# Output projections finished token tile by token tile, with residual and norm behind each tile

**Trace summary.** The page is one execution under the profiler, slowest core; times in us unless marked ns, Lnnn a source line. Parts: engine busy times, 40 slices in busy tenths (PEclk is TensorE's granted clock), DMA queues, the critical chain, the costliest instruction groups (busy, mean ns, idle before and its releaser), DMA issues.

```text
span 981.8 us, 15311 instructions
## 1 busy us (share of the span) xinstructions
PE 896.2 (91%) x5704; PEld 678.3 (69%) x5704; DVE 470.8 (48%) x844; ACT 412.3 (42%) x889; POOL 38.3 (4%) x73
## 2 busy tenths in 40 slices
PE   2899999989979999898895999999989999898995
PEld 1576666767757777655684788888867887665784
DVE  0542333212167777455625824243356566466824
ACT  3421112102166766456536622142246666456623
POOL 0000000000000000121002000000000000110002
PEclk9899999989999999999898899999999999999898
DMA  9845655465510111497224122524201021487422
GB/s 337 336 149 183 229 203 174 153 252 178 171 45 23 43 65 44 142 342 261 94 85 147 34 94 69 194 83 153 83 25 44 25 84 44 158 294 232 178 82 107
DMA packets 71723, 138.47 MB, mean 141 GB/s; under 512 B 4592, under 2 KB 22256, under 8 KB 71536
## 3 DMA queue, kind: packets, MB, share of 16 engines
q1 hardware_dynamic: 68976, 127.15, 38.0%
q0 software_dynamic: 2688, 10.49, 2.8%
HBM read 121.37 MB, written 16.25 MB: 140 GB/s over the span
## 4 chain that ended last, share of the span: by engine, by line
PE 83%; ACT 4%; DVE 4%; DMA 4%; issue 3%; SPq 1%; POOL 0%; DVEq 0%; ACTq 0%
PE bank L1499 19%; PE bank L1501 18%; PE bank L1500 18%; PE bank L1558 3%; PE bank L1540 3%; PE bank L1798 2%; PE bank L1662 2%; PE bank L1712 2%; PE bank L1673 2%; PE bank L1681 2%; PE bank L1814 2%; PE bank L1723 1%; DMA subs<-in_subln_b 1%; PE bank L1513 1%; PE bank L1761 1%
## 5 line engine op out<-in xcount | busy, mean ns | idle before, releaser
L1499 PE MATMUL bank<-w_parts,h_parts 128*128 128x512 f32 x640 | 257.7, 403 | 7.3 <-DVE h_parts L1080 3.7
L1501 PE MATMUL bank<-w_parts,h_parts 128*128 128x512 f32 x640 | 251.7, 393 | 0.0
L1500 PE MATMUL bank<-w_parts,h_parts 128*128 128x512 f32 x640 | 251.4, 393 | 0.0
L687 ACT ACTIVATE w_parts<-arena 128x1024 fp32r<-128x1024 f32 x64 | 67.4, 1054 | 213.0 <-PE bank L1501 198.8
L1499 PEld LDWEIGHTS bank<-w_parts,h_parts 128*128 128x128 f32 x640 | 121.6, 190 | 44.6 <-issue 14.1
L1074 DVE TENSOR_TENSOR w_parts<-arena,w_parts 128x1024 fp32r<-128x1024 f32 x64 | 78.2, 1222 | 130.3 <-ACT w_parts L687 129.8
L1501 PEld LDWEIGHTS bank<-w_parts,h_parts 128*128 128x128 f32 x640 | 121.3, 190 | 26.4
L1500 PEld LDWEIGHTS bank<-w_parts,h_parts 128*128 128x128 f32 x640 | 121.7, 190 | 23.7
L1499 PE MATMUL bank<-h_parts,w_parts 128*128 128x320 f32 x256 | 90.0, 352 | 1.5 <-ACT arena L777 0.8
L1501 PE MATMUL bank<-h_parts,w_parts 128*128 128x320 f32 x256 | 79.4, 310 | 0.0
L1500 PE MATMUL bank<-h_parts,w_parts 128*128 128x320 f32 x256 | 79.2, 309 | 0.0
(11 more groups left out here) (157 smaller groups left out, 1160.5 us busy)
## 6 DMA issues: line engine op xcount, KB each, us to landing
arena<-in_w_in_a SPq DMA_DIRECT2D x32, 512.0 KB, 5.7
arena<-in_mod_w_b SPq DMA_DIRECT2D x24, 512.0 KB, 4.8
arena<-in_mod_w_a SPq DMA_DIRECT2D x4, 2048.0 KB, 15.8
arena<-in_mod_w_kv SPq DMA_DIRECT2D x16, 512.0 KB, 5.2
arena<-in_cache_a_k SPq DMA_DIRECT2D x8, 1024.0 KB, 6.5
arena<-in_cache_a_v SPq DMA_DIRECT2D x8, 1024.0 KB, 5.7
arena<-in_w_kv_b SPq DMA_DIRECT2D x16, 512.0 KB, 3.7
arena<-in_w_in_b SPq DMA_DIRECT2D x16, 512.0 KB, 3.7
```

The source lines that it names most:

```text
L687: nc.scalar.activation(whl[:, n % 2, 0, :], wraw[n % 2], ACT.Copy).then_inc(s_whi, 1)
L1499: mm(out, ah, wh, start=start, stop=False)
L1500: mm(out, ah, wl, start=False, stop=False)
L1501: return mm(out, al, wh, start=False, stop=stop)
```

**Timings so far.**

| what | value |
|---|---|
| time, median of 3 runs | 985.95 us (985.11 to 986.8) |
| profiled execution, its time | 983.55 us |
| its span | 981.8 us |
| TensorE busy | 896.2 us (91%) |
| VectorE busy | 470.8 us (48%) |
| ScalarE busy | 412.3 us (42%) |
| GpSimd busy | 38.3 us (4%) |
| granted TensorE clock, mean | 0.97 |
| chain that ended last | TensorE 83%, ScalarE 4%, VectorE 4%, DMA 4%, issue 3% |

**Computes.**

```python
y = jnp.dot(o.reshape(b, t, SB_WIDTH) * jax.nn.silu(g), p['w_out_a'][i])
x = x + gate[:, None, :] * _rmsnorm(y, p['ln_post_a'][i])
...
kv_shift, kv_scale = jnp.split(_adaln(c, p['mod_w_kv'], p['mod_b_kv']), 2, axis=-1)
h = _rmsnorm(x, p['ln_kv']) * (1.0 + kv_scale[:, None, :]) + kv_shift[:, None, :]
kb, vb = jnp.split(jnp.dot(h, p['w_kv_b']), 2, axis=-1)
...
h = _rmsnorm(x, p['ln_pre_b'][j]) * (1.0 + scale[:, None, :]) + shift[:, None, :]
q, g = jnp.split(jnp.dot(h, p['w_in_b'][j]), [DA_QK_WIDTH], axis=-1)
...
y = jnp.dot(o.reshape(b, t, DA_WIDTH) * jax.nn.silu(g), p['w_out_b'][j])
x = x + gate[:, None, :] * _rmsnorm(y, p['ln_post_b'][j])
```

**Modification.** In the second chunk of each output projection the last four k-tiles, instead of two, run token tile by token tile. The residual of a tile is one operation of VectorE over all 1024 columns; ScalarE's scaling and GpSimd's addition are gone. After layer one, the sum of squares, the root and the normalising of tile t-1 are placed between the operations of tile t. The first weight slot of chunk 8 is split inside that sequence. The stage "xb" starts with the prompt's first group, then the samples' group; four groups instead of five are transposed ahead of chunk 8, and the others are spread over its k-tiles 1 to 5 instead of 0 to 2. A new semaphore lets ScalarE split the K/V part once the samples' half is there.

```diff
@@ -283,14 +283,14 @@
-        NORM_DVE, NORM_ACT = (4, 0, 2), (1, 3)
+        NORM_DVE, NORM_ACT, NORM_DVE_B = (4, 0, 2), (1, 3), (0, 2, 4)
...
         s_rot = sem("rotated")
-        s_yv, s_ysr, s_yr, s_ys, s_x2, s_x2p, s_xr, s_xs = (sem(n) for n in (
-            "y_variance", "y_sqrt", "y_rstd", "y_scaled", "x_updated_dve", "x_updated_pool", "x_back", "x_spilled"))
+        s_yv, s_ysr, s_yr, s_x2, s_xr, s_xs, s_skv = (sem(n) for n in (
+            "y_variance", "y_sqrt", "y_rstd", "x_updated", "x_back", "x_spilled", "samples_kv"))
         s_gact, s_gate = sem("gate_silu"), sem("gated")
...
@@ -339,11 +339,12 @@
 
         ALL = [("s", 0), ("s", 1)] + [("p", k) for k in range(KT)]
         MIXED = [("s", 0)] + [("p", k) for k in range(4)] + [("s", 1)] + [("p", k) for k in range(4, KT)]
+        MIXED_B = [("p", 0), ("s", 0), ("p", 1), ("p", 2), ("p", 3), ("s", 1)] + [("p", k) for k in range(4, KT)]
         HALVES = [[("s", j)] + [("p", 4 * j + k) for k in range(4)] for j in range(2)]
 
         STAGES = [("xa", MIXED, (6, 7, 6, 7, 6, 6, 7, 6, 7, 6)), ("ka", ALL, (6,)),
                   ("q1a", HALVES[0], (6,)), ("q2a", HALVES[1], (4, 5, 6)),
-                  ("xb", MIXED, (5, 6, 7)), ("kb", ALL, (5, 6, 7)),
+                  ("xb", MIXED_B, (5, 6, 7)), ("kb", ALL, (5, 6, 7)),
                   ("q1b", HALVES[0], (5, 6, 7)), ("q2b", HALVES[1], (4, 5, 6, 7)),
                   ("og", ALL[2:] + ALL[:2], (5, 6, 7))]
         tr_of, uses = {}, []
...
@@ -384,7 +385,7 @@
         beside = {}
         for k, idx in ((0, 4), (1, 5), (4, 7), (4, 8), (5, 9)):
             beside.setdefault((A0, k), []).append(("xa", idx))
-        for k, idx in ((0, 5), (0, 6), (1, 7), (2, 8), (2, 9)):
+        for k, idx in ((1, 4), (2, 5), (2, 6), (3, 7), (4, 8), (5, 9)):
             beside.setdefault((B0, k), []).append(("xb", idx))
         for k, idx in ((0, 4), (0, 5), (1, 6), (1, 7), (3, 8), (3, 9)):
             beside.setdefault((YB, k), []).append(("og", idx))
...
@@ -401,10 +402,13 @@
 
         def split_ready(eng, name, k):
 
-            if name in ("xa", "kv"):
-                st = "xa" if name == "xa" else "xb"
-                wait_group_read(eng, st, ("p", k))
-                wait_group_read(eng, st, ("s", k // 4))
+            if name == "xa":
+                wait_group_read(eng, "xa", ("p", k))
+                wait_group_read(eng, "xa", ("s", k // 4))
+            elif name == "kv":
+                n = next(n for n, g in tr_of["xb"] if g == ("p", k))
+                eng.wait_ge(s_trA, tr_done(n, "act"))
+                eng.wait_ge(s_skv, k // 4 + 1)
             elif name == "ya":
                 eng.wait_ge(s_gate, k + 1)
             elif name == "b":
...
@@ -420,7 +424,7 @@
 
             if stage == "xa":
                 return {2: (0,), 3: (1,), 4: (2, 3), 6: (4,), 7: (5,), 8: (6,), 9: (7,)}.get(idx, ())
-            return {2: (0,), 3: (1,), 4: (2,), 5: (3,), 7: (4,), 8: (5,), 9: (6, 7)}.get(idx, ())
+            return {1: (0,), 2: (1,), 3: (2,), 4: (3,), 6: (4,), 7: (5,), 8: (6,), 9: (7,)}.get(idx, ())
 
         tr_out = {"ka": kT, "q1a": qT, "kb": kbT, "q1b": qbT}
 
...
@@ -629,15 +631,6 @@
             with pool.Fori(0, NSEQ // 2) as it:
                 for b in range(2):
                     stage_new(it * 2 + b, b, kT, qT, ktc, qb, c_q, c_z)
-            def residual(layer):
-
-                pool.wait_ge(s_xr, 32 + 16 * layer)
-                for t in range(TT):
-                    pool.wait_ge(s_ys, layer * TT + t + 1)
-                    nc.gpsimd.tensor_tensor(x[:, t, 0:NC], x[:, t, 0:NC], ysb[:, t, 0:NC], ALU.add).then_inc(s_x2p, 1)
-                pool.wait_ge(s_x2p, (layer + 1) * TT)
-
-            residual(0)
 
             pool.wait_ge(s_rot, 1)
             store("bk", kbn, 9)
...
@@ -695,29 +689,54 @@
                 act.wait_ge(s_yv, layer * TT + t + 1)
                 nc.scalar.activation(yvar[:, 2, t:t + 1], yvar[:, 1, t:t + 1], ACT.Sqrt).then_inc(s_ysr, 1)
 
-            def y_scale(layer, t):
-
-                act.wait_ge(s_yr, layer * TT + t + 1)
-                act.wait_ge(s_pjV, freed[(YA, YB)[layer], t][1][1])
-                nc.scalar.activation(ysb[:, t, 0:NC], ysb[:, t, 0:NC], ACT.Copy, scale=yvar[:, 0, t:t + 1]).then_inc(s_ys, 1)
+            def y_square(ci, t):
+
+                act.wait_ge(s_pj, TT * ci + t + 1)
+                act.wait_ge(s_pjA, freed[ci, t][0][1] - 1)
+                nc.scalar.activation(junk[t % 2], ps[t][:, :], ACT.Square, scale=D ** -0.5,
+                                     accum_out=ysq[:, chunks[ci][2], t:t + 1]).then_inc(s_pjA, 1)
+
+            def y_end(layer):
+
+                def x_square(t):
+                    act.wait_ge(s_x2, t + 1)
+                    square_sum(xh2, TT + t, t)
+
+                def x_root(t):
+                    act.wait_ge(s_var, t + 2)
+                    nc.scalar.activation(ss[:, TT + t:TT + t + 1], ss[:, TT + t:TT + t + 1], ACT.Sqrt).then_inc(s_sqrt, 1)
+
+                def x_normed(t):
+                    if t in NORM_ACT:
+                        act.wait_ge(s_rstd, t + 2)
+                        normed(xh2, TT + t, t)
+
+                for t in range(TT):
+                    y_square((YA, YB)[layer] + 1, t)
+                    if layer == 0 and t:
+                        x_square(t - 1)
+                    y_root(layer, t)
+                    if layer == 0 and t:
+                        x_root(t - 1)
+                        x_normed(t - 1)
+                if layer == 0:
+                    w_high(SL * B0)
+                    x_square(NT)
+                    x_root(NT)
 
             def read(ci):
 
                 kind, c = chunks[ci][0], chunks[ci][2]
+                if kind[0] == "y":
+                    if c == 1:
+                        return y_end(int(ci >= YB))
+                    for t in range(TT):
+                        y_square(ci, t)
+                    return
                 for t in range(TT):
                     for e, v_ in freed[ci, t]:
-                        if e != "act":
-                            continue
-                        act.wait_ge(s_pj, TT * ci + t + 1)
-                        if kind[0] == "y":
-                            act.wait_ge(s_pjA, v_ - 1)
-                            nc.scalar.activation(junk[t % 2], ps[t][:, :], ACT.Square, scale=D ** -0.5,
-                                                 accum_out=ysq[:, c, t:t + 1]).then_inc(s_pjA, 1)
-                            if c == 1 and t:
-                                y_root(int(ci >= YB), t - 1)
-                                if t > 1:
-                                    y_scale(int(ci >= YB), t - 2)
-                        else:
+                        if e == "act":
+                            act.wait_ge(s_pj, TT * ci + t + 1)
                             nc.scalar.activation(dst_of[kind][:, t, NC * (c % 2):NC * (c % 2 + 1)], ps[t][:, :],
                                                  ACT.Copy).then_inc(s_pjA, 1)
 
...
@@ -870,16 +891,11 @@
                 silu(k)
                 h_high("ya", k - 1)
             h_high("ya", KT - 1)
-            stream(YA, B0, split=2, ahead=1)
-
-            y_root(0, NT)
-            y_scale(0, NT - 1)
-            y_scale(0, NT)
-            square_sums(1, xh2, lambda t: (act.wait_ge(s_x2, t + 1), act.wait_ge(s_x2p, t + 1)))
+            stream(YA, B0, split=2)
             w_high(SL * B0 + 1)
             modulate("xb", "kv", hkv32, 2)
             act.wait_ge(s_xs, 16 * TT)
-            stream(B0, YB, 2)
+            stream(B0, YB, 3)
 
 
             act.wait_ge(s_stored["bk"], 32)
...
@@ -1085,37 +1098,53 @@
                 nc.vector.tensor_scalar(yvar[:, 1, t:t + 1], ysq[:, 0, t:t + 1], ysq[:, 1, t:t + 1], EPS, ALU.add, ALU.add)\
                     .then_inc(s_yv, 1)
 
-            def residual(layer, t):
-
-                dve.wait_ge(s_ysr, layer * TT + t + 1)
-                nc.vector.reciprocal(yvar[:, 0, t:t + 1], yvar[:, 2, t:t + 1]).then_inc(s_yr, 1)
-                dve.wait_ge(s_yr, layer * TT + t + 1)
-                dve.wait_ge(s_xr, 32 + 16 * layer)
-                dve.wait_ge(s_pjV, freed[(YA, YB)[layer] + 1, t][1][1])
-                nc.vector.scalar_tensor_tensor(x[:, t, NC:D], ysb[:, t, NC:D], yvar[:, 0, t:t + 1], x[:, t, NC:D],
-                                               ALU.mult, ALU.add).then_inc(s_x2, 1)
+            def y_gated(ci, t):
+
+                c = chunks[ci][2]
+                dve.wait_ge(s_pjA, freed[ci, t][0][1])
+                if c == 1:
+                    y_variance(int(ci >= YB), t)
+                gate = G[int(ci >= YB)][:, int(t == NT), NC * c:NC * (c + 1)]
+                nc.vector.tensor_tensor(ysb[:, t, NC * c:NC * (c + 1)], ps[t][:, :], gate, ALU.mult).then_inc(s_pjV, 1)
+
+            def y_end(layer):
+
+                for t in range(TT):
+                    y_gated((YA, YB)[layer] + 1, t)
+                    if layer == 0 and t:
```

(137 more changed lines are left out.)

**After the run.**

| | before | changed |
|---|---|---|
| median, 20 runs each | 983.77 us (979.6 to 986.8) | 980.69 us (973.79 to 982.99) |
| profiled execution, its time | 983.55 us | 975.6 us |
| its span | 981.8 us | 973.8 us |
| TensorE / VectorE / ScalarE / GpSimd busy | 896.2 / 470.8 / 412.3 / 38.3 us | 895.3 / 474.1 / 407.8 / 24.0 us |

A forecast was written before the change was run, and what follows sets the result against it. The prediction took TensorE to bound the kernel nearly everywhere except between the layers and at the end. Gains of 3.2 and 2.7 us summed to 5.9, from 985.95 to 980.0 us, 8 times in 10 between 976.8 and 983.2.

The forecast's parts named there:

- The end: End of the kernel, after TensorE's last work: 2.7 us gained, last residual ending near 976.0 in place of 978.66.
- the last tile: At the kernel's end: the last token tile is ready 1.0 us later, at 973.0.
- the same store: At the kernel's end: the store behind the last residual is unchanged.
- The stall ahead of a chunk's fourth weight slot: In both second chunks: slot ready 2.33 us after one comes free, two steps take 1.30, TensorE stalls about 1.0 us.
- That the stalls are worth it: Both second chunks: despite stalls of about 1.0 us each, 3.2 us gained between the layers and 2.7 at the end.
- The rounds of ScalarE and VectorE: Between the layers: sum of squares, residual and four small operations with handovers take about 3.5 us per tile.
- five tiles from 522 end near 536: Between the layers: five tiles' rounds end near 536, the samples' norm near 540, chunk 8 starts near 543.7.
- Chunk 8 started 5.31 us earlier: Between the layers: chunk 8 was forecast to start near 543.7 in place of 548.19, 4.5 us earlier.
- The extra transposes: Inside chunk 8: three more transpose groups at 0.35 to 0.5 us each give back 1.3 us.
- that leaves 3.2 us: Between the layers: chunk 8's start 4.5 us earlier, less 1.3 for extra transposes, leaves a 3.2 us gain.

**Why the prediction was right in its direction and too large in its size.**

The prediction was 5.9 us faster, 980.0 from 985.95: 3.2 between the layers and 2.7 at the end. Measured are 3.3 us (ratio 0.9966, from 0.9949 to 0.9982). That the median, 980.69 us, lies so near the 980.0 is luck: the forecast gain was 2.6 us too large, and the kernel before measured 983.77 us over 20 runs in place of the 985.95 that the sum began with.

The main cause of the gain is the end of the kernel: the last four k-tiles run tile by tile, so that each tile's residual is done before the next tile comes, and VectorE alone does it, without GpSimd's late additions. The end is 2.62 us shorter; with two k-tiles per tile in place of four it was only 0.92 shorter, so the order of the steps makes 1.70 of it. The 0.92 is what the new residual, by VectorE alone and behind its own tile, gives with the old order; no run takes that apart further. With the end alone changed, the kernel was 2.4 us faster than before (0.9976, from 0.996 to 0.9991), and its end 2.50 us shorter. The rest, 0.83 us, comes from between the layers, that is ahead of and in chunk 8, the first projection that needs the new x.

- **The end, predicted at 2.7 us: right.** It measured 2.62. Its parts were nearly right: the last tile was to be ready 1.0 us later and was 1.42 later, the round behind it took a little less than predicted, and the same store follows the last residual: 3.04 us from 970.76 to the end of the span, where it was 3.14.
- **The stall ahead of a chunk's fourth weight slot, predicted at 1.0 us in each layer: there, but too small.** It measured 1.27 in both (1.50 from one matmul's start to the next in place of 0.23). A slot holds the weights of two k-tiles; the prediction let ScalarE begin to split it together with the two steps (six matmuls) that hide the splitting, but ScalarE begins 0.26 us behind them (510.05 against 509.79 in the changed kernel).
- **That the stalls are worth it: right.** The early start of the rounds pays for them. With two k-tiles per tile in place of four both stalls vanished, and the kernel took 5.7 us more: chunk 8 started 4.02 us later, and the end was 1.70 longer.
- **The rounds of ScalarE and VectorE, predicted at 3.5 us per tile: nearly**, 3.17 (from the first tile's residual at 516.57 to the fifth's at 529.23, four rounds). The prediction's "five tiles from 522 end near 536" is four rounds of 3.5 as well; five would end at 539.5. Chunk 8 started 5.31 us earlier, where 4.5 was predicted.
- **The extra transposes, predicted at 1.3 us: right**, 1.35.
- **The term that failed is "that leaves 3.2 us" between the layers; 0.83 was left.** The sum took the k-tiles behind chunk 8's start to last as long as before. They didn't. Chunk 8's first twelve matmuls ran at half the clock, 0.43 in place of 0.23 us each, so its first k-tile took 5.84 us in place of 3.54. In the kernel before, 28 transposes ahead of chunk 8 ran at the half clock, and the clock was back when the chunk began; now 16 lay ahead of it. That it is this work that brings the clock back in time rests on comparing the traces; no run varied it alone. With TensorE's waits filled with matmuls whose results are thrown away, the clock stayed at full, the k-tile took 3.51 us, and the kernel was 2.8 us faster than the changed one (0.9938 of before in place of 0.9966; 2.74 us between the layers). The kernel before already showed the granted clock at 0.50 of full from 532 to 548 us, and the prediction had no term for it.
- **A smaller term was missing as well**: chunk 8's fourth weight slot is split only behind the last transpose group, and k-tile 6 waited 0.75 us for it. With that splitting one group earlier the wait was gone and 0.68 us of the stretch with it (74.79 in place of 75.47).

With the clock (2.30) and the slot (0.75) in the sum, the lead of 5.31 us, less the transposes' 1.35, becomes 0.91, against the measured 0.83.

**What to carry to other kernels.**

When a gap of the matmul engine is cut short, look at its granted clock on both sides of the gap: preparatory work that was slow in the gap may have been what brought the clock back, and moving it behind the start of the main work hands the slow stretch to the main work. When the order of a chunk's last steps is changed, list for each double-buffered weight slot when it comes free and when it is wanted; a slot that is wanted 1.10 us behind the start of its splitting, which takes 2.37 us, costs the difference, 1.27 us, each time. Compare profiled executions from a shared mark just ahead of the change, since here 4.45 of the 8.0 us between them arose before it.

**What the runs showed of the hardware that was not expected.**

- In the changed kernel's wait between the layers the granted clock fell although four transposes stood in the gap: it was 1.00 until 528, 0.94 to 530, 0.50 from there, with 0.33 and 0.47 us of TensorE work in those two stretches.
- It stayed at 0.50 while TensorE was busy at 1.90 of 2 us with transposes (534 to 536) and all through 538 to 542 with matmuls back to back, and came back near 543.4.
- In the kernel before, VectorE's residual over 512 columns took 0.75 us with GpSimd idle but 0.84 to 1.57 while GpSimd added at the same time; in the changed kernel, over 1024 columns and with GpSimd idle, each took 1.28 us. So VectorE alone needs for a whole tile less than it sometimes needed for half of one beside GpSimd.

```profile
526.40 0.75 DVE L1095 SCALAR_TENSOR_TENSOR arena<-arena,yvar 128x512 f32<-128x512 f32 x1
...
532.70 2.95 POOL L637 TENSOR_TENSOR arena<-arena 128x512 f32<-128x512 f32 x2 [0.40 <-ACT arena L702]
...
532.96 1.57 DVE L1095 SCALAR_TENSOR_TENSOR arena<-arena,yvar 128x512 f32<-128x512 f32 x1
```
